# Recurrence of an RWKV-7 layer: the intra-chunk matrices of a head from one product on 64 rows, both token-major forms from one transpose

### What is the reference?

```python
def step(S, inp):
    r_t, k_t, v_t, d_t, kk_t, a_t = inp
    sk = jnp.einsum('bhij,bhj->bhi', S, kk_t)
    S = (S * d_t[:, :, None, :] - sk[..., :, None] * (kk_t * a_t)[:, :, None, :]
         + v_t[..., :, None] * k_t[:, :, None, :])
    return S, jnp.einsum('bhij,bhj->bhi', S, r_t)

S0 = jnp.zeros((B, H, N, N), jnp.float32)      # 16 heads of 64
_, out = lax.scan(step, S0, seq)               # 512 tokens
```

### Which lines change?

One tile BK holds, for each head, beta and kappa side by side (the order swapped for the second head of a pair), and AR holds alpha and rho side by side. One product with 64 rows of contraction gives the four matrices of a head; the two heads of a pair go to two banks. One transpose of BK gives beta and kappa token-major. The masks work on 64-partition halves, 2 for N, 2 for AK and 4 for RM in each group where there was one each, so 16 in place of 6 in a chunk. ScalarE builds BK and AR in 12 copies, after level 1 of the chunk before, and takes btok and ktok out in halves; VectorE builds bdA alone and GpSimd bdV alone. The turn of bdV moves behind the first products of level 0.

```diff
-    names = ["bdA", "bdB", "bdK", "bdV", "N", "AK", "RM", "btok", "ktok", "vtok", "X", "Y", "Pm", "ST"]
+    names = ["bdA", "BK", "AR", "bdV", "N", "AK", "RM", "btok", "ktok", "vtok", "X", "Y", "Pm", "ST"]
...
+    part = [slice(64 * e, 64 * e + 64) for e in range(2)]
+    half = lambda x, e, f: x[part[e], :, part[f]]
+    low = lambda m, e, f: m[part[e], part[f]].rearrange("p (q c) -> p q c", q=1).to_broadcast([64, GRP, CH])
...
             with pe.Fori(0, NCH) as c:
                 for g in both:
-                    n, s = 2 * c + g + 1, B[g]
-                    rc = lambda q, g=g: rho[:, GRP * g + q, ds(c * CH, CH)]
-                    pe.wait_ge(S["built_dve"], 8 * c + 4 * g + 4 + 1)
+                    s = B[g]
+                    pe.wait_ge(S["built_act"], 12 * c + 6 * g + 6 + 1)
                     pe.wait_ge(S["out"], 2 * c + 1)
-                    four(bk[g][0], lambda q: s["bdB"][:, q, :], lambda q: s["bdA"][:, q, :], S["ab"])
-                    pe.wait_ge(S["built_pool"], 8 * c + 4 * g + 4 + 1)
                     pe.wait_ge(S["sum"], 2 * c + 1)
-                    four(bk[g][1], lambda q: s["bdK"][:, q, :], lambda q: s["bdA"][:, q, :], S["ak"])
+                    for q in range(GRP):
+                        for e in range(2):
+                            last = pe.matmul(bk[g][e][:, q, :], s["BK"][part[e], q, :], s["AR"][part[e], q, :],
+                                             start=True, stop=True)
+                            if q == GRP - 1:
+                                last.then_inc(S[f"st{e}"], 1)
+                    pe.wait_ge(S["u_sb"], 2 * c + 1)
+                    turn(bk[g][3], s["BK"], S["ts"])
+                for g in both:
                     pe.wait_ge(S["w_sb"], 2 * c + 1)
-                    rm = k.bank[4 * g + 2][:, :].rearrange("p (q c) -> p q c", c=CH)
-                    for i, b in enumerate(("bdB", "bdK")):
-                        for q in range(GRP):
-                            last = pe.matmul(rm[:, GRP * i + q, :], s[b][:, q, :], rc(q), start=True, stop=True)
-                    last.then_inc(S["rm"], 1)
-                for g in both:
-                    n, s = 2 * c + g + 1, B[g]
-                    pe.wait_ge(S["u_sb"], 2 * c + 1)
-                    turn(bk[g][3], s["bdB"], S["tb"])
-                    pe.wait_ge(S["nmask"], n + 1)
-                    turn(bk[g][0], s["bdK"], S["tk"])
-                    pe.wait_ge(S["kmask"], n + 1)
-                    turn(bk[g][1], s["bdV"], S["tv"])
-                for g in both:
-                    n, s = 2 * c + g + 1, B[g]
-                    pe.wait_ge(S["y1"], n + 1)
-                    pe.wait_ge(S["rmask"], n + 1)
-                    turn(bk[g][2], s["Y"], S["ty"])
+                    pe.wait_ge(S["y1"], 2 * c + g + 1 + 1)
+                    turn(bk[g][2], B[g]["Y"], S["ty"])
                 for l in range(LEVELS):
                     for g in both:
                         s = B[g]
                         m = 2 * c + g + 1
                         if l == 0:
                             pe.wait_ge(S["x1"], m + 1)
-                            pe.wait_ge(S["btok"], m + 1)
+                            pe.wait_ge(S["btok"], 4 * c + 2 * g + 2 + 1)
+                            pe.wait_ge(S["ktok"], 4 * c + 2 * g + 2 + 1)
                         else:
                             pe.wait_ge(S["x"], 8 * c + 2 * (l - 1) + g + 1 + 1)
                         pe.wait_ge(S["levels"], 10 * c + 5 * g + l + 1 + 1)
                         four(bk[g][3], lambda q: s[f"lev{l + 1}"][:, q, :], lambda q: s["X"][:, q, :], S["p"])
                         if l > 0:
                             turn(bk[g][1], B[g]["X"], S["yt"])
+                    if l == 0:
+                        for g in both:
+                            pe.wait_ge(S["built_pool"], 4 * c + 2 * g + 2 + 1)
+                            turn(bk[g][2], B[g]["bdV"], S["tv"])
                     for g in both:
                         s = B[g]
                         m = 2 * c + g + 1
                         pe.wait_ge(S["p_sb"], 10 * c + 2 * l + g + 1 + 1)
                         if l == 0:
-                            pe.wait_ge(S["ktok"], m + 1)
-                            pe.wait_ge(S["vtok"], m + 1)
+                            pe.wait_ge(S["kmask"], 4 * c + 2 * g + 2 + 1)
+                            pe.wait_ge(S["rmask"], 8 * c + 4 * g + 4 + 1)
                         else:
                             pe.wait_ge(S["y"], 10 * c + 2 * (l - 1) + g + 1 + 1)
                         if l < LEVELS - 1:
@@ -526,6 +522,8 @@
                     n, s = 2 * c + g + 1, B[g]
                     pe.wait_ge(S["zero_state"], 2 + 1)
                     pe.wait_ge(S["state"], 2 * c + 1)
+                    pe.wait_ge(S["built_dve"], 4 * c + 2 * g + 2 + 1)
+                    pe.wait_ge(S["vtok"], n + 1)
                     four(bk[g][2], lambda q: s["bdA"][:, q, :], lambda q: s["ST"][:, q, :], S["w"],
...
             def chunk(c, more):
                 for g in both:
                     n, s = 2 * c + g + 1, B[g]
-                    dve.wait_ge(S["ab"], n + 1)
                     dve.wait_ge(S["levels"], 10 * c + 1)
-                    dve.tensor_tensor(s["N"], bk[g][0], strict, ALU.mult).then_inc(S["nmask"], 1)
-                    dve.wait_ge(S["nmask"], n + 1)
+                    for e in both:
+                        dve.wait_ge(S[f"st{e}"], n + 1)
+                        dve.tensor_tensor(half(s["N"], e, e), half(bk[g][e], e, 0), low(strict, e, e),
+                                          ALU.mult).then_inc(S["nmask"], 1)
+                    dve.wait_ge(S["nmask"], 4 * c + 2 * g + 2 + 1)
                     dve.wait_ge(S["u"], 2 * c + 1)
                     dve.tensor_tensor(s["Y"], s["N"], lev[0], ALU.mult).then_inc(S["first"], 1)
                     dve.wait_ge(S["first"], n + 1)
                     dve.tensor_tensor(s["Y"], idn, s["Y"], ALU.subtract).then_inc(S["y1"], 1)
-                    dve.wait_ge(S["ak"], n + 1)
-                    dve.tensor_tensor(s["AK"], bk[g][1], strict, ALU.mult).then_inc(S["kmask"], 1)
-                    dve.wait_ge(S["rm"], n + 1)
+                for g in both:
+                    s = B[g]
+                    rmv = s["RM"].rearrange("p q c -> p (q c)").rearrange("p (i q c) -> p i q c", i=2, c=CH)
+                    incl = lambda e: k.c("incl")[part[e], :].rearrange("p (q c) -> p q c", q=1).to_broadcast([64, GRP, CH])
                     dve.wait_ge(S["o"], 2 * c + 1)
-                    flat = lambda x: x.rearrange("p q c -> p (q c)").rearrange("p (r c) -> p r c", c=CH)
-                    dve.tensor_tensor(flat(s["RM"]), flat(bk[g][2]), incl, ALU.mult).then_inc(S["rmask"], 1)
+                    for e in both:
+                        dve.tensor_tensor(half(s["AK"], 1 - e, e), half(bk[g][e], 1 - e, 0), low(strict, 1 - e, 1 - e),
+                                          ALU.mult).then_inc(S["kmask"], 1)
+                        for i in both:
+                            at = e if i == 0 else 1 - e
+                            dve.tensor_tensor(rmv[part[at], i, :, :], half(bk[g][e], at, 1), incl(at),
+                                              ALU.mult).then_inc(S["rmask"], 1)
...
                     pool.wait_ge(S["w"], 2 * c + 1)
                     pool.nop(nofuse=True)
-                    spread(pool, B[g]["bdV"], vv, g, c, S["built_pool"])
-                    spread(pool, B[g]["bdK"], kap, g, c, S["built_pool"])
-                    pool.wait_ge(S["built_pool"], 8 * c + 4 * g + 4 + 1)
+                    spread(pool, B[g]["bdV"], vv, g, c, S["built_pool"], True)
+                    pool.wait_ge(S["built_pool"], 4 * c + 2 * g + 2 + 1)
...
+            def build(c):
+                act.wait_ge(S["ts"], 2 * c + 1)
+                for e in both:
+                    act.wait_ge(S[f"st{e}"], 2 * c + 1)
+                for g in both:
+                    s, mine, now = B[g], slice(GRP * g, GRP * g + GRP), ds(c * CH, CH)
+                    for e in both:
+                        take_out(half(s["BK"], e, e), bet[part[e], mine, now], S["built_act"])
+                        take_out(half(s["BK"], e, 1 - e), kap[part[e], mine, now], S["built_act"])
+                    take_out(s["AR"][:, :, 0:CH], alp[:, mine, now], S["built_act"])
+                    take_out(s["AR"][:, :, CH:2 * CH], rho[:, mine, now], S["built_act"])
...
+                    act.wait_ge(S["ts"], n + 1)
                     act.wait_ge(S["ds"], 2 * c + 1)
-                    take_out(s["btok"], bk[g][3], S["btok"])
-                    act.wait_ge(S["tk"], n + 1)
-                    take_out(s["ktok"], bk[g][0], S["ktok"])
-                    act.wait_ge(S["tv"], n + 1)
-                    take_out(s["vtok"], bk[g][1], S["vtok"])
+                    for e in both:
+                        take_out(half(s["btok"], e, e), half(bk[g][3], e, e), S["btok"])
+                    for e in both:
```

(58 more changed lines are left out.)

### Where does the old version spend its time?

How to read it: one execution, slowest core, us unless ns; L and a number is a source line. 1 busy time by engine, 2 the same in 40 slices (tenths; PEclk the granted TensorE clock), 3 DMA queues, 4 the chain that set the end, 5 groups by cost and what they waited for, 6 DMA issues and landing times. The chain is left out here.

```text
span 2642.6 us, 38861 instructions
## 1 busy us (share of the span) xinstructions
PE 2387.9 (90%) x13209; PEld 1816.9 (69%) x13209; DVE 1520.2 (58%) x2389; ACT 1134.2 (43%) x1696; POOL 228.2 (9%) x248
## 2 busy tenths in 40 slices
PE   7998999999979999969997899389999999999928
PEld 3446999996358888834655544378988898898813
DVE  6653555554344442231017772388998999899832
ACT  7301222222024442101003671178888888888810
POOL 0002333340000000010000000200000000000020
PEclk9999999999789999979998899589999999999959
DMA  3110000002012222222232000299999999999741
GB/s 148 64 64 0 1 0 0 0 0 119 0 64 95 95 97 95 79 95 97 87 106 78 1 1 0 79 367 352 365 352 352 351 368 338 361 360 363 280 151 64
DMA packets 97886, 389.20 MB, mean 147 GB/s; under 512 B 11489, under 2 KB 12001, under 8 KB 93665
## 3 DMA queue, kind: packets, MB, share of 16 engines
q1 hardware_dynamic: 91904, 367.95, 38.0%
q0 software_dynamic: 5920, 20.46, 2.1%
HBM read 374.20 MB, written 12.07 MB: 146 GB/s over the span
## 5 line engine op out<-in xcount | busy, mean ns | idle before, releaser
L2011 DVE TENSOR_TENSOR moe_lo<-moe_raw,moe_hi 128x1024 fp32r<-128x1024 f32 x506 | 605.6, 1222 | 85.9 <-ACT moe_hi L1965 83.6
L1965 ACT ACTIVATE moe_hi<-moe_raw 128x1024 fp32r<-128x1024 f32 x506 | 532.6, 1059 | 126.4 <-PE bank L1956 64.6
L1938 PE MATMUL bank<-moe_hi,moe_gh 128*128 128x256 f32 x1320 | 377.0, 286 | 24.2 <-DVE moe_h L2020 16.1
L1939 PE MATMUL bank<-moe_lo,moe_gh 128*128 128x256 f32 x1320 | 372.4, 282 | 0.0
L1940 PE MATMUL bank<-moe_hi,moe_gl 128*128 128x256 f32 x1320 | 372.0, 282 | 0.0
L1938 PEld LDWEIGHTS bank<-moe_hi,moe_gh 128*128 128x128 f32 x1320 | 250.2, 190 | 30.9 <-DVE moe_h L2020 21.9
L1939 PEld LDWEIGHTS bank<-moe_lo,moe_gh 128*128 128x128 f32 x1320 | 250.3, 190 | 0.6
L1940 PEld LDWEIGHTS bank<-moe_hi,moe_gl 128*128 128x128 f32 x1320 | 250.3, 190 | 0.0
L1000 DVE TENSOR_TENSOR ffn_lo<-ffn_raw,ffn_hi 128x1024 fp32r<-128x1024 f32 x66 | 80.9, 1226 | 206.7 <-ACT ffn_hi L971 206.7
L461 PE MATMUL bank<-slot_a 128*128 128x128 f32 (+1 forms) x1216 | 161.6, 278 | 0.0
L971 ACT ACTIVATE ffn_hi<-ffn_raw 128x1024 fp32r<-128x1024 f32 x66 | 70.0, 1061 | 194.2 <-PE bank L947 104.6
(11 more groups left out here) (326 smaller groups left out, 4113.9 us busy)
## 6 DMA issues: line engine op xcount, KB each, us to landing
moe_raw<-in_m_up SPq DMA_DIRECT2D x341, 512.0 KB, 5.9
moe_raw<-in_m_down SPq DMA_DIRECT2D x165, 512.0 KB, 6.4
ffn_raw<-in_w_up SPq DMA_DIRECT2D x44, 512.0 KB, 3.5
slot_a<-in_w_rkv SPq DMA_DIRECT2D x6, 2048.0 KB, 8.0
ffn_raw<-in_w_down SPq DMA_DIRECT2D x22, 512.0 KB, 3.4
rows_y<-moe_y POOLq DMA_DIRECT2D x15, 512.0 KB, 6.9
slot_b<-in_w_kv SPq DMA_DIRECT2D x6, 1024.0 KB, 4.8
slot_a<-in_w_o_a SPq DMA_DIRECT2D x2, 2048.0 KB, 10.8
```

The costliest lines, as they stand in the source:

```text
L1938: pe.matmul(out, gh[:, cols], wh[:, w], start=first, stop=False)
L1939: pe.matmul(out, gh[:, cols], wl[:, w], start=False, stop=False)
L1965: act.activation(hi[u % RING][:, :], raw[u % RING][:, :], ACT.Copy).then_inc(s["hi"], 1)
L2011: dve.tensor_tensor(lo[u % RING][:, :], raw[u % RING][:, :], f32(hi[u % RING][:, :]), ALU.subtract).then_inc(s["lo"], 1)
```

### How fast was the old version?

| | before |
|---|---|
| time, median of 3 runs | 2648.06 us (2646.6 to 2648.7) |
| the profiled execution: its time, its span | 2644.26 us, 2642.6 us |
| PE, DVE, ACT, POOL busy | 90%, 58%, 43%, 9% |
| one chunk: the same RM mask of group 0 (L586) starts at | 439.43 us and 488.42 us, 49.0 us apart |
| ACT, operations of L647 in the phase | 604 ns (88) and 598 ns (80) for 128x512 |
| next timeline rows: first product of group 1 in level 0 (L461 load) | 447.07 us |
| DVE, 64x256 copies of L550 | 378 ns (24) and 375 ns (24) |

### What was predicted before the run?

It took each chunk's head to be bound by VectorE and GpSimd making N, not by TensorE. 8 x 0.5 to 1.4, plus 7 x 0.3, less 2, gave +4 to +11 us: 2655 us, range 2638 to 2668.

### What happened to the run time?

Change in run time: +0.61%.

The changed kernel takes 2664.36 us (median of 4 runs, 2660.14 to 2665.59), the kernel before 2647.33 us beside it (2646.26 to 2648.70). The ratio is 1.0061, 95% interval 1.0044 to 1.0079: 17.0 us slower. The profiled execution of the changed kernel took 2660.14 us (span 2658.4), its fastest, so the traces differ by 15.8 us only.

What follows compares the result with a forecast made beforehand.

Steps and rivals of the forecast that it cites:

- TensorE does not set the length of the head: Head of each 49.0 us chunk: TensorE waits for what VectorE and GpSimd make of N, so it cannot run ahead.
- some 7.5 us of its own work in these 12.2 us: From first product (482.98) to next level 0 (495.18): 12.2 us, of which TensorE's own work fills only some 7.5 us.
- N 0.5 to 1.4 us later: Chunk head: products wait for the state sum and two half masks replace one, so N is ready 0.5 to 1.4 us later.
- the 1.9 us of the upper bound: Products ahead of the N mask: 16 instructions at 0.11 to 0.12 us take 1.9 us, putting the mask at 486.0.
- The lower bound: Products ahead of the N mask: mask at 485.1 if the two 64-row products overlap by half.
- Group 1's first level product moved by -0.4 to +0.5 us: Behind GpSimd's six masks, 9.4 us in all, the last ending 1.0 us ahead before: product moves -0.4 to +0.5 us.
- The two turns of bdV in the path, +0.9 us: Right behind group 1's first product, where TensorE did not wait: two turns of bdV add 0.9 us.
- the forecast 0.5 to 1.4: Head of each chunk, group 1's first product and turns of bdV together: +0.5 to +1.4 us per chunk.
- ScalarE's twelve copies, 3.6 us long and 0.3 us in the path: Between levels 1 and 2: 3.6 us of copies against 2.7 us idle; cost 0 to 1.1 us per chunk, 0.3 likely.
- The initial build 1 to 2 us shorter: Start of the kernel: a shorter initial build gives back 1 to 2 us once.
- the sum: Whole kernel: 8 x 0.5 to 1.4, plus 7 x 0.3, less 2, gives +4 to +11 us.
- The way to a faster kernel that was named: GpSimd's 1.5 us masks near 1.3 and 64-row products overlapping fully: level 0 1.5 us sooner per chunk, 2637 us; faster 0.30.

### Why was the prediction right on the direction and low on the size?

The forecast was 2655 us, a little slower, from 2638 to 2668; the kernel took 2664.36 us, 17.0 us slower. The main cause, and the part that was not forecast, is TensorE's clock. The change takes work from TensorE in the head of each chunk (from its first product to level 0), while what TensorE waits for comes hardly sooner. The idle time made the clock fall from 2.4 to 1.2 GHz for 3 to 7 us in that head. With all idle stretches filled by useless products the same kernel took 2655.59 us at full clock, 7.7 us less of a loss (9.3 us to the kernel before, where it had been 17.0), and in the traces the low clock cost seven chunks 7.1 us. Nearly as much, 8 x 0.87 = 7.0 us, comes from the two transposes ("turns") of bdV that stand in TensorE's path, and about 7 x 0.46 = 3.2 us from ScalarE's copies. With all three repaired the kernel took 2646.21 us beside 2646.30 us for the kernel before.

- That TensorE does not set the length of the head, but waits for what VectorE and GpSimd make of N: right. With 14 of 16 rho products left out of the kernel before, a chunk at full clock took 49.06 us in place of 48.99. But some 7.5 us of its own work in these 12.2 us, as the prediction had it, does not come out of the trace: the kernel before waits only 0.76 and 0.62 us in that stretch, so its work was about 10.8 us.
- N 0.5 to 1.4 us later, since all products now wait for the state sum: right. The mask starts 0.55 us later relative to the decay of the state, and its two halves end 0.75 us later (0.88 us against 0.68; the forecast had 0.75 for the two). It is at the low end because the 64-row products overlap fully: 16 instructions in 1.0 us, not the 1.9 us of the upper bound. The lower bound was called an overlap by half, but had the same 1.0 us.
- Group 1's first level product moved by -0.4 to +0.5 us (by the forecast's own terms, 0.5 to 1.4 less 1.0, -0.5 to +0.4): right, it moved by -0.33 us. GpSimd's chain of six masks got no longer, 9.3 us from first to last against 9.4 before.
- The two turns of bdV in the path, +0.9 us: right. With them moved into a wait the chunk at full clock took 49.17 us in place of 50.04, and the kernel 2655.94 us, 7.0 us slower than the kernel before. With group 1's gain taken off, the head grew by 0.47 us, the low end of the forecast 0.5 to 1.4.
- ScalarE's twelve copies, 3.6 us long and 0.3 us in the path: small misses. They take 4.20 us and cost 0.46 us; cut in two, levels 1 and 3 were 9.33 us apart as before the change instead of 9.79. Head and copies give 0.93 us of the 1.05 us per chunk at full clock; the other 0.12 us lie behind level 3 and were not traced.
- The initial build 1 to 2 us shorter: right as far as it goes. The first N mask comes 1.2 us sooner after the phase ahead (7.01 us after its last VectorE operation in place of 8.24), but the first chunk itself is 1.4 us longer, with a clock of 0.50 for part of it.
- The step that failed is the sum: it priced the head at full clock and counted TensorE's new idle time as free ("removing instructions gains only if N comes earlier"). The trace of the kernel before shows what was at stake: a granted clock of 1.00 in the seven chunks behind the first, with TensorE idle for 0.76 and 0.62 us in the head and busy for 48.1 of 49.0 us. After, it was busy for 44.2 of 50.1 us. The missing term measured 7.7 us; without it the forecast of +4 to +11 us holds (+9.3 us).
- The way to a faster kernel that was named, GpSimd's masks running faster and the products overlapping fully, came true in its second half alone: the masks of group 0 still take 1.6 and 1.5 us each.

The Trainium skill, "TensorE: Matmul & The Clock Gate", section "HAM oscillation — how this bites in real kernels", says that waits between bursts of matmuls put the array back to its half clock, again in each pass of a loop. The trace agrees: 0.50 in the head of the chunk, 1.00 in the rest, again in the next.

By the same section the penalty is half of the throttled time. For a chunk of the changed kernel whose clock was low for about 6.8 us, that makes an estimate of 3.4 us. The measurement decides, and is less: 1.6 us over a chunk at full clock, and nothing for a low stretch of 3.4 us in the next chunk, because the slowed products still ended 1.17 us before TensorE could go on, which was when GpSimd's next mask was ready. With two of the waits filled, 3.4 us of low clock made a chunk 1.6 us longer, close to the estimate of 1.7 us. So the rule gives an upper bound where other engines set the pace.

### What carries over to other kernels?

Before taking work from TensorE, look at what ends the waits around it. If those come from other engines, the saved time becomes idle time, and idle time can halve the clock of the products that follow: add that as a term, or fill the wait with work that is due later (the turns of bdV here, 0.87 us per chunk) and only then with useless products. When an experiment fills idle time, fill all of it: with waits of 1.0 and 2.3 us left, the clock still fell in five chunks of seven and nothing was gained (2664.69 us).

### What did the runs show of the hardware?

- Two products of 64 rows on the two halves of the array overlap almost fully in float32: 16 instructions in 1.00 us of loads, where 16 of 128 rows take 1.87 us. The Trainium skill has this in "TensorE: Matmul & The Clock Gate", "Part 3: Packing small matmuls — row/col tiling": matmuls in different row groups run at once. The trace agrees, and the change between 64-row products and 128-row transposes cost at most the 0.17 us of idle time ahead of group 1's products.
- With two of the waits filled, waits of 1.03 and 2.34 us were left in the head, and the clock halved right behind the second in five chunks of seven. In the kernel before, with waits of 0.76 and 0.62 us, it halved in none of the seven chunks behind the first. How many chunks grow by it varies from kernel to kernel: four of seven in the changed kernel, all seven with ScalarE's copies cut in two, every second one in the kernel before with fewer products.
- A half mask of 64 partitions and 256 columns costs VectorE 0.42 us where the full one of 128 and 512 costs 0.68: sixteen in place of six need 2.6 us more per chunk. In the changed kernel they end 0.06 us before the products that wait for them, which stand behind the turns of bdV; with the turns moved they held nothing that was seen either.
